# A hybrid decoder step on eight cores: zero products and weight quarters at the beginning, retention in chunks of 128 with two f32 states in turn

### Which function is being tuned?

```python
h = rms_norm(x, norm_g)
z = h @ w_in                                   # 13,312 columns
q = rotary(rq, pos); k = rotary(rk, pos) * 256 ** -0.5
# retention, chunk of C rows (any C gives the same result), S is 256 x 256 in f32
s = (qc @ kc.T) * inner                        # gamma ** (i - j), 0 above the diagonal
o = s @ vc + (qc @ S) * q_dec                  # q_dec = gamma ** (i + 1)
S = S * gamma ** C + (kc * k_dec).T @ vc       # k_dec = gamma ** (C - 1 - j)
o = rms(o) * ret_norm_g * silu(rg)
y_ret = o @ w_ret_o
# branch B, the first to be computed
pre = cc * cu
conv = conv_b + conv_w[0] * pre[t-2] + conv_w[1] * pre[t-1] + conv_w[2] * pre[t]
y_conv = (cb * conv * silu(cg)) @ w_conv_o
```

### What does the change do?

Constants: `RC2` goes from 256 to 128, and with it the mask, the decays and the factor of the state.

The beginning. The first eight weight blocks are packed in quarters; block 0 is loaded in four transfers with a semaphore each; the loads of the x tiles from the fifth on wait for the third tile's norm; `hT` has one buffer for each tile; PE gets products of zeros (`warm`); the first quarter's product is formed tile by tile.

```diff
+        def wquarter(q, after=()):
+            P.op('pool', lambda e: e.dma_start(out=wsl[0][:].rearrange("p k n -> p (k n)")[:, q * 1024:(q + 1) * 1024],
+                                               in_=wb[0][:, q * 1024:(q + 1) * 1024]),
+                 reads=list(after), writes=[B_w[0][q]], dma_sem='w0q%d' % q)
...
-            x_load()
+            if t == 1:
+                for _ in range(4):
+                    x_load(after=[B_xs[2]])
+            elif t > 1:
+                x_load()
...
+        def tile_mm(f, q, t):
+            c0 = (t % 4) * 128
+            for k in range(8):
+                mm(psf[f][:, c0:c0 + 128], W4[0][:, q, k, :], hT[:, k, t * 128:(t + 1) * 128], k == 0, k == 7, [B_hTt[t], B_w[0][q]], B_psf[f])
+
+        P.op('pool', lambda e: e.memset(qms[:], 0.0), writes=[B_mx])
+        fwarm = falloc()
+
+        def warm(n):
+            for _ in range(n):
+                mm(psf[fwarm][:], qms[:, 0:128], qms[:, 128:640], True, True, [B_mx], B_psf[fwarm])
+
+        warm(28)
+        wquarter(0, after=[B_xr[0]])
         x_sq()
+        wquarter(2)
         x_sq()
-        wissue(1)
+        wquarter(1)
         x_mul()
+        x_sq()
+        wquarter(3)
+        x_mul()
+        x_sq()
+        fu0 = falloc()
+        x_tr()
+        warm(3)
         x_sq()
         x_mul()
         x_tr()
-        x_sq()
+        tile_mm(fu0, 0, 0)
+        warm(2)
         x_mul()
         x_tr()
-        x_sq()
-        wissue(2)
-        x_mul()
+        tile_mm(fu0, 0, 1)
+        warm(2)
         x_tr()
-        x_sq()
-        x_mul()
-        x_tr()
+        tile_mm(fu0, 0, 2)
+        tile_mm(fu0, 0, 3)
+        ffree(fwarm)
```

The first two channel blocks then go in another order (before: block 0 and block 1 of each group in turn), and a small copy between groups goes from POOL to DVE:

```diff
-        for g in range(5):
-            x0['lim'] = 4 * (g + 2)
-            conv_item(0, g, W0, BW0, 0, 0, slot=x_slot)
-            conv_item(1, g, W1, BW1, 1, 1, slot=x_slot)
...
+        conv_item(0, 0, W0, BW0, 0, 0, slot=slot_a, banks={0: fu0})
+        P.tag = 'conv'
+        fb = {q: falloc() for q in (0, 2, 1, 3)}
+        x_sq()
+        x_tr()
+        for t in range(4, 8):
+            if t < 6:
+                x_mul()
+                x_tr()
+            for q in (0, 2, 1, 3):
+                tile_mm(fb[q], q, t)
...
+        conv_item(0, 1, W0, BW0, 0, 0, slot=x_slot, banks=fb)
+        for (c, g, lim) in ((1, 0, 10), (1, 1, 12), (0, 2, 14), (1, 2, 16), (0, 3, 17), (1, 3, 17), (0, 4, 17), (1, 4, 17)):
+            x0['lim'] = lim
+            conv_item(c, g, (W0, W1)[c], (BW0, BW1)[c], c, c, slot=x_slot)
```

The retention. Scores are four squares of 128, the state is updated four times in each item, from one f32 buffer into the other, the bf16 states have four buffers, one of the two transpose banks becomes a seventh product bank, and v, the gate and the normalised outputs have a buffer for each tile:

```diff
+            for c in range(4):
                 for dch in range(2):
-                    mm(psf[fs][:, 0:256], th_[ki][:, dch * 512 + t0:dch * 512 + t0 + 128],
-                       th_[qi][:, dch * 512 + t0:dch * 512 + t0 + 256], dch == 0, dch == 1, [B_th[ki], B_th[qi]], B_psf[fs])
-                for dch in range(2):
-                    mm(psf[fs][:, 256:384], th_[ki][:, dch * 512 + t0 + 128:dch * 512 + t0 + 256],
-                       th_[qi][:, dch * 512 + t0 + 128:dch * 512 + t0 + 256], dch == 0, dch == 1, [B_th[ki], B_th[qi]], B_psf[fs])
...
+                    o_ = dch * 512 + c * 128
+                    mm(psf[fs][:, c * 128:(c + 1) * 128], th_[ki][:, o_:o_ + 128], th_[qi][:, o_:o_ + 128], dch == 0, dch == 1,
+                       [B_th[ki], B_th[qi]], B_psf[fs])
...
+            S, BS = S32[n % 2], B_S32[n % 2]
+            So, BSo = S32[(n + 1) % 2], B_S32[(n + 1) % 2]
             if n > 0:
-                P.op('dve', lambda e: e.scalar_tensor_tensor(out=S32, in0=S32, scalar=CDX[h], in1=psf[fkv][:], op0=ALU.mult, op1=ALU.add),
-                     reads=[B_psf[fkv], BL_S32], writes=[BL_S32])
+                P.op('dve', lambda e: e.scalar_tensor_tensor(out=S, in0=So, scalar=CDX[h], in1=psf[fkv][:, 0:512], op0=ALU.mult, op1=ALU.add),
+                     reads=[B_psf[fkv], BSo], writes=BS)
...
+                mm(oview, stm1[:, c * 128:(c + 1) * 128], vtm1[:, c, :], True, n == 0, [B_stm1, B_vtm1[c]], B_psf[f])
                 if n > 0:
                     for dch in range(2):
-                        mm(oview, th_[qdi][:, dch * 512 + c * 128:dch * 512 + c * 128 + 128], Sbf[n % 2][:, dch, :], False, im == nmm - 1,
-                           [B_th[qdi], B_Sbf[n % 2]], B_psf[f])
-                        im += 1
+                        mm(oview, th_[qdi][:, dch * 512 + c * 128:dch * 512 + c * 128 + 128], Sbf[c][:, dch, :], False, dch == 1,
+                           [B_th[qdi], B_Sbf[c]], B_psf[f])
```

The order: an item's outputs move into the middle of the next item's k projection, its transposes back (`tail`) and the samples' output into the middle of a q projection, and `kdm` of the samples, before one DVE instruction behind the state updates, is made by four ACT instructions ahead of them:

```diff
-            P.op('dve', lambda e: e.tensor_tensor(
-                out=kdm, in0=psh[hi][:, 0:256].unsqueeze(1).to_broadcast([128, 4, 256]),
-                in1=rmd[:, h * 4:(h + 1) * 4].unsqueeze(2).to_broadcast([128, 4, 256]), op=ALU.mult),
-                reads=[B_psh[hi]] + BL_rmd, writes=BL_kdm)
+            for r in range(4):
+                P.op('act', lambda e, r=r: e.activation(out=kdm[:, r, :], in_=psh[hi][:, 0:256], func=AF.Copy, scale=rmd[:, h * 4 + r:h * 4 + r + 1]),
+                     reads=[B_psh[hi]] + BL_rmd, writes=BL_kdm)
...
+            def mid_k(i=i):
+                if i > 0:
+                    outs_of(i - 1, qdp)
+                    pend['rest'].pop(0)()
+
+            ki = prot(i, 256, mid_k)
...
-            sx = i % 2
-            r_scores(ki, qi, sx)
-            if i > 0:
-                tail(i - 1)
+            r_scores(ki, qi)
+            if g == 0:
+                samp_b(h)
+                P.tag = 'ret'
...
-            kv_state(h, 2 * g)
-            kv_cast(h, 2 * g)
-            kv_state(h, 2 * g + 1)
...
+            for c in range(4):
+                kv_state(h, 4 * g + c)
+                if c < 3 or g == 3:
+                    kv_cast(h, 4 * g + c)
+
+            def mid_q(i=i, h=h, g=g):
                 P.tag = 'ret'
+                if i > 0:
+                    tail(i - 1)
+                s_out(h, g)
+                P.tag = 'ret'
...
-            fo = [o_chunk(2 * g, qdi, sx), o_chunk(2 * g + 1, qdi, sx)]
-            kv_cast(h, 2 * g + 1)
-            fins.append(o_norm(fo))
```

More of the change, by code:

```diff
@@ L196, in _consts @@
     qdecX = np.exp(lg64[:, None] * (r[None, :] + 1.0))
[L197 to L200, removed]
+    kdecX = np.exp(lg64[None, :] * (RC2 - 1.0 - j[:, None])) / 16.0
     cdX = np.exp(lg64 * RC2)
@@ L242, in _pack_weights @@
         for (name, c0, n, off) in blk:
-            wb[i, :, :, off:off + n] = ws[name][:, c0:c0 + n].reshape(8, 128, n).transpose(1, 0, 2)
+            part = ws[name][:, c0:c0 + n].reshape(8, 128, n).transpose(1, 0, 2)
+            if i < 8:
+                wb[i].reshape(128, 4, 8, 128)[:, off // 128] = part
+            else:
+                wb[i, :, :, off:off + n] = part
     return wb.reshape(len(blocks), 128, 4096)
@@ L283, in build_nc @@
         mgd = sb("mgd", [128, 8, NT], BF16)
-        B_hTg = [[Buf('hTa'), Buf('hTb')] for _ in GROUPS]; B_hT = B_hTg
+        B_hTt = [[Buf('hTa'), Buf('hTb')] for _ in range(NTILE)]
+        B_hTg = [B_hTt[g * 4:min(g * 4 + 4, NTILE)] for g in range(5)]; B_hT = B_hTg
         B_ob = [[Buf('ob') for _ in GROUPS] for _ in range(8)]
@@ L289, in build_nc @@
         wsl = [sb("w%d" % i, [128, 8, 512], BF16) for i in range(NSLOT)]
-        B_w = [Buf('w%d' % i) for i in range(NSLOT)]
+        B_w = [[Buf('w%d' % i) for _ in range(4)] for i in range(NSLOT)]
         gaux = sb("gaux", [128, D])
@@ L294, in build_nc @@
         qdecS = sb("qdecS", [128, 4, 8])
-        idb = sb("idb", [128, 128], BF16); ones = sb("ones", [128, 128], BF16)
+        idb = sb("idb", [128, 128], BF16); vtmS = sb("vtmS", [128, 256], BF16)[:]
+        BL_vtmS = [Buf('vtmS')]
         mhalf = sb("mhalf", [128, 8])
@@ L536, in build_nc, with project_items @@
         RCq = RC + [B_k2]
-        def project_items(bidx, first, hook=None):
+        def project_items(bidx, first, hook=None, order0=None):
+            plain = [(c2, g) for c2 in range(2) for g in range(5)]
             for j in range(4):
                 W, BW = wget()
-                for c2 in range(2):
-                    fc = j * 2 + c2
-                    for g in range(5):
+                order = order0 if j == 0 and order0 else plain
+                assert sorted(order) == plain
+                for c2 in (None,):
+                    for (c2, g) in order:
+                        fc = j * 2 + c2
                         P.tag = 'proj%d' % bidx
@@ L574, in project_items @@
                         ffree(fy)
-                        if c2 == 1 and g == 4:
+                        if (c2, g) == order[-1]:
                             wdone()
@@ L636, in conv_item, with grp @@
                 n = GROUPS[g][1]
-                def grp(si, off):
+                def grp(si, q):
+                    if q in banks:
+                        if slot:
+                            slot(si, 1)
+                        return banks[q]
                     f = falloc()
@@ L705, in conv_item, with slot_a @@
```

(91 more changed lines are left out.)

247 lines of the change are left out of this document (133 added, 114 removed).

### What did one profiled run look like?

One profiled execution on the slowest core, in us unless ns is written; L12 is line 12 of the kernel. 1 busy time (PEld: TensorE's weight loads), 2 busy tenths in 40 slices (PEclk: granted clock), 3 DMA queues, 4 the chain that ended last, 5 costly groups with the idle time before them and its releaser, 6 DMA issues.

```text
span 1247.0 us, 22033 instructions; the slowest of 8 cores (1237.0 to 1247.0 us)
## 1 busy us (share of the span) xinstructions
PE 1169.9 (94%) x7140; PEld 598.7 (48%) x7140; DVE 584.7 (47%) x1058; ACT 460.5 (37%) x1010; POOL 332.4 (27%) x424
## 2 busy tenths in 40 slices
PE   2889999999999999999999989989889889999997
PEld 1445444545554545554444545545545445454443
DVE  3764445442222465556122365565566565322276
ACT  3442233322222444443222245445455445322143
POOL 2332222221000111011333434334334334333300
PEclk9999999999999999999999999989989989999999
DMA  9634111112555886873511125724724733911074
GB/s 217 196 85 68 34 35 35 34 35 44 97 102 102 158 141 110 134 126 62 134 34 35 35 85 160 175 92 170 171 104 153 170 119 101 262 35 35 2 238 184
DMA packets 38000, 134.34 MB, mean 108 GB/s; under 512 B 4736, under 2 KB 8960, under 8 KB 33024
## 3 DMA queue, kind: packets, MB, share of 16 engines
q0 software_dynamic: 10080, 56.63, 26.9%
q1 hardware_dynamic: 27808, 76.30, 18.7%
HBM read 160.56 MB, written 28.98 MB: 152 GB/s over the span
## 4 chain that ended last, share of the span: by engine, by line
PE 76%; DVE 8%; ACT 6%; issue 5%; DMA 3%; POOL 1%; SPq 1%; DVEq 0%; ACTq 0%; POOLq 0%
PE psf L416 75%; DVE tf L1107 3%; PE psh L419 1%; DMA mgd<-xp 1%; ACT ob L1238 1%; DMA arF<-c_cos 1%; DMA nrp<-arF 1%; ACT th L944 1%; ACT arH L1304 1%; ACT mgd L476 1%; DVE th L953 1%; ACT arH L1255 0%; ACT arH L1200 0%; DVE arF L1296 0%; DVE ssb L940 0%
## 5 line engine op out<-in xcount | busy, mean ns | idle before, releaser
L416 PE MATMUL psf<-hT,w 128*128 128x512 bf16 (+1 forms) x3456 | 684.5, 352 | 3.2 <-ACT hT L499 1.6
L416 PEld LDWEIGHTS psf<-hT,w 128*128 128x128 bf16 x3456 | 313.0, 98 | 329.8 <-issue 14.9
L416 PE MATMUL psf<-ob,w 128*128 128x512 bf16 (+1 forms) x960 | 196.1, 347 | 0.0
L556 ACT ACTIVATE tf<-psf,hbg 128x512 f32<-128x512 f32 (+1 forms) x95 | 60.1, 633 | 203.8 <-PE psf L416 199.8
L416 PEld LDWEIGHTS psf<-ob,w 128*128 128x128 bf16 x960 | 86.9, 98 | 90.6
L567 DVE SCALAR_TENSOR_TENSOR tf<-tf,psf 128x512 f32<-128x512 f32 (+1 forms) x79 | 47.9, 607 | 172.4 <-PE psf L416 164.2
L416 PE MATMUL psf<-w,hT 128*128 128x512 bf16 (+1 forms) x608 | 127.5, 362 | 1.1 <-ACT th L944 1.1
L571 POOL TENSOR_TENSOR mgd<-tf,mgd 128x512 bf16<-128x512 f32 (+1 forms) x79 | 78.8, 1005 | 156.2 <-DVE tf L567 156.2
L1107 DVE TENSOR_TENSOR tf<-psf,arF 128x512 f32<-128x512 f32 (+1 forms) x160 | 95.6, 610 | 37.4 <-POOL arH L1110 13.9
L416 PEld LDWEIGHTS psf<-w,hT 128*128 128x128 bf16 x608 | 58.4, 98 | 58.4 <-issue 1.5
L1110 POOL TENSOR_TENSOR th<-tf 128x512 bf16<-128x512 f32 x32 | 40.7, 1271 | 155.0 <-DVE tf L1107 110.6
(11 more groups left out here) (180 smaller groups left out, 1181.7 us busy)
## 6 DMA issues: line engine op xcount, KB each, us to landing
w<-wb POOLq DMA_DIRECT2D x38, 1024.0 KB, 8.7
mgd<-xp SPq DMA_DIRECT2D x16, 512.0 KB, 12.6
arH<-cmk POOLq DMA_DIRECT2D x12, 512.0 KB, 14.5
arH<-cmv POOLq DMA_DIRECT2D x10, 512.0 KB, 10.4
gaux<-sret SPq DMA_DIRECT2D x8, 512.0 KB, 4.6
xbuf<-sret SPq DMA_DIRECT2D x8, 512.0 KB, 5.4
stgt<-sret SPq DMA_DIRECT2D x8, 512.0 KB, 4.9
hbt<-sret SPq DMA_DIRECT2D x8, 512.0 KB, 6.1
```

Of the source, the lines that this page charges most:

```text
L416: P.op('pe', lambda e: e.matmul(out, lhsT=lhsT, rhs=rhs, start=start, stop=stop), reads=reads, writes=[wbuf])
L556: P.op('act', lambda e, fg=fg, ti=ti, n=n, bcol=bcol: e.activation(out=tf[ti][:, 0:n], in_=psf[fg][:, 0:n], func=AF.Tanh, bias=hbg[:, bcol ...
```

### How fast was the old version?

| what | us |
|---|---|
| time, median of 2 (lowest to highest) | 1245.87 (1245.35 to 1246.38) |
| the profiled execution's own time | 1248.51 |
| its span on the slowest core (core 6) | 1247.0 |
| spans of the 8 cores | 1237.0 to 1247.0 |
| mean granted TensorE clock of the cores | 0.988 to 0.993 |
| PE busy on core 6 | 1169.9 (94%) |
| DVE, ACT, POOL busy | 584.7, 460.5, 332.4 |
| chain of work that ended last: PE, DVE, ACT, issue, DMA | 76%, 8%, 6%, 5%, 3% |

### Did it help?

The edit saved 1.4% of the run time.

The changed kernel took 1228.6 us (median of 7, 1227.8 to 1231.4 but for one disturbed run) against 1246.1 us (median of 6): a ratio of 0.9862, 95% interval 0.9849 to 0.9876, 17.5 us or 1.4% faster. The forecast was 1203 us, 1190 to 1222: the direction was right, the gain was 40% of what was forecast, and the time lies outside the range. A gain of 1.4% is within the 2% to which the forecast gave a chance of 0.11.

The account below looks back on a forecast made before the run. The prediction took TensorE to bound the kernel, the other engines being busy under half the span. From 1246 us it took 20 (idle), 6 (clock), 6 (columns) and 11 (beginning), giving 1203 us, range 1190 to 1222.

Parts of the forecast that it names:

- TensorE's idle time in the retention, forecast 20 of 29 us off: Retention, 805 to 1120 us: PE idles 29 us; kdm on ACT and outputs filling the rotation's time take 20 us off.
- The three waits of 12.2 us: Retention: 12.2 of PE's 29 us idle are three waits for the DVE instruction that makes kdm; ACT makes it earlier.
- The clock, forecast 6 us back: Retention: granted clock of 0.97 costs some 9 us, having fallen behind the long waits; 6 us expected back.
- The columns, forecast 6 us: Retention: score columns per item from 1,536 to 1,024, products with v likewise, less one more state product per head: 6 us.
- The beginning, forecast 11 us: First 27 us: earlier real products, clock raised by zero products and the other order of blocks save 11 us.
- the 8 that were forecast: Beginning: with quarters and single tiles, real products can start some 8 us earlier.
- the transfer rate stays: Beginning: x tiles and weights come at some 220 GB/s, and this stays.
- The rival, 64 state updates with their casts all waited for: Retention: 64 updates instead of 32; waiting for added ones costs 42 us, 1282 us; slower by over 2% had chance 0.03.
- The retention part of the sum: Retention's share of the forecast gain: 20 us idle, 6 us clock and 6 us columns, 32 us.

### Why was the prediction right in its direction and too large?

The main cause of the 17.5 us that were measured is the retention's new order and buffers: with the beginning left as it was, the kernel still took 1237.3 us against 1248.0. Within it the place of the samples' preparation carries most: with the masked k (kdm) put back on VectorE and behind the four state updates, the kernel took 1246.1 us, and TensorE waited 7.5 us for it and 2.7 us for the next instruction, on every core. The main cause of what was missing is a queue: the rotation's sin table waits for its cos table to land, and SyncE with it. Given a buffer and a semaphore of its own, in four lines, the changed kernel took 1211.4 us, 37 us below the kernel before.

- **TensorE's idle time in the retention, forecast 20 of 29 us off.** This is the step that failed. The 29 us were those of the slowest core from 805 to 1120 us. From 700 to 1130 us, which holds the whole retention of both kernels, the median core idled 33.4 us before and 21.3 after: 12 us. The forecast priced only waits that stood in the old trace. It did not follow the product of q with its decay, which moved ahead of the norms on GpSimd. It now meets a table that landed after 12 to 20 us at 23 of 24 head changes of the eight cores: at one of them GpSimd stood 8.45 us for it, the samples' norm came late, and TensorE waited 7.5 to 15.5 us by core for their output. On three cores the sin table came late as well, VectorE waited 6.3 to 12.6 us for it, and TensorE 8.7 to 15.2 us for the rotation. With the sin half split the idle time is 13.4 us, so the forecast 20 us come.
- **The three waits of 12.2 us, forecast to go because kdm moves to ScalarE.** They went, but the reading was wrong, and that they went as forecast is partly luck. The instruction that TensorE waited for masks the samples' scores; it stands behind kdm, and what held both was mostly the store of the last head's state from the single f32 buffer, for which VectorE stood 8.1 to 14.3 us by core. The second f32 buffer takes this wait away (no wait for the store on any core afterwards). The move of kdm pays because there are now four state updates ahead of it, by the 14 us above. Neither was tried on the kernel before by itself.
- **The clock, forecast 6 us back.** It came back only where the waits went. By core it was 0.97 to 0.98 over 740 to 1050 us before, 0.96 to 0.99 in the changed kernel, and 0.98 to 1.00 with the sin half split. Behind one wait of 7.59 us 8 matmuls took 3.62 us, and 1.89 us without it. The Trainium skill, page "TensorE: Matmul & The Clock Gate", section "HAM oscillation — how this bites in real kernels", describes such a wait that leaves the next work at half rate. This trace agrees.
- **The columns, forecast 6 us.** The 8 score products of an item took 0.61 us, against 0.82 before: 0.21 us, as the forecast had it (0.22). The outputs' part was not measured by itself.
- **The beginning, forecast 11 us.** The size was wrong. Real products start at 15.2 instead of 27.1 us, 12 us earlier, more than the 8 that were forecast; but the convolution ended only 3.1 us earlier, and the run without this part of the change puts its worth at some 5 us. The products that begin early catch up with the x tiles and with the second block: TensorE idled 7.2 us between 20 and 40 us at a DMA share of 0.89 to 0.97. A further transfer of 2.1 MB there moved the convolution's end by 5.1 us. The forecast had said that the transfer rate stays, and had not drawn the conclusion. The products of zeros bring nothing: without them 1230.4 us in a session where the changed kernel by its ratio would take 1230.9.
- **The rival, 64 state updates with their casts all waited for.** It did not happen: 686 and 616 ns each, as before, and no wait of TensorE for them above 0.4 us.

The retention part of the sum came out only for a kernel whose tables are there in time: from the end of the convolution to the end of the retention's output projection the median core took 31.5 us less with the sin half split, against a forecast 32, and 19.6 less in the kernel as it was changed. In the kernel before the same split was worth 6.6 us and in the changed one 20. The change did not create the queue's wait; it made it cost three times as much.

Why a table issued at nearly the same time lands in 8 rather than 17 us is open. In most cases it goes along with one thing: the table went out just ahead of the first of two weight blocks of 1,024 KB with the split (767.06 against 768.20 us on core 5) and just behind it without (767.60 against 767.09). No run changed this order alone. The Trainium skill, page "DMA: Bandwidth & Descriptors", section "Issuing engines are not separate DMA queues", says that transfers begun by any engine run interleaved on the same 16 engines. SyncE's table and GpSimd's blocks holding each other up would fit that.

### What carries over to other kernels?

When an instruction moves earlier in an engine's order, look up when its operands land, above all small tables, and what stands behind it in that order: a wait that cost nothing at its old place may hold back a norm at the new one. Follow a wait back past the instruction that ended it: here an instruction three places ahead of it on the same engine had stood until its buffer was stored. Two loads into halves of one buffer under one semaphore made the issuing engine stand here until the first had landed (60 to 76 us by core in the retention), and every later load with it; read the issue times of the load queue before pricing the engines. And an earlier first product is only worth what the transfers behind it can feed: here 12 us of head start were worth 3 to 5.

### What did the runs show of the hardware that was not expected?

- A transfer of 64 KB needed 15.8 to 18.7 us from issue to landing (median of three on each core) when almost all went out just behind a weight block, and 7.4 to 10.1 us when almost all went out just ahead of it. In the kernel before a table of 128 KB, issued 12.6 us or more behind the second of the two blocks, landed in 3.0 to 6.3 us. Its size said nothing of its time.
- In the kernel before the wait stood one load ahead: the mask and q decay table shared a buffer and a semaphore, and on core 6 the table was issued only 12.7 us after the mask, when that had landed (781.66 and 794.40 us). The changed kernel gives each its own semaphore and puts the table first, which brings it beside the weight blocks.
- The eight cores run the same instructions, and in the changed kernel their spans lie 17 us apart (1209.6 to 1226.7 us, 10 us before), with other waits on each: in the retention TensorE idled 16.5 us on the fastest core and 28.7 us on the slowest. With the sin half split they lie 6.3 us apart (1204.8 to 1211.1).
